# Modulation weights of the first norm in pairs of column blocks, inside the first chunk loop

### What does this kernel compute?

```python
mod_l = jnp.split((jax.nn.silu(c) @ ada_w[l] + ada_b[l])[:, None, :], N_MOD, axis=-1)
mod_c = jnp.split(jax.nn.silu(c_ctx) @ ada_w[l] + ada_b[l], N_MOD, axis=-1)
pl = modulate(rms_norm(xl, norm1_g[l]), mod_l[0], mod_l[1]) @ w_in[l]
pc = modulate(rms_norm(xc, norm1_g[l]), mod_c[0], mod_c[1]) @ w_in[l]
# rms_norm(x, g) = x * rsqrt(mean(x * x) + EPS) * g
# modulate(h, shift, scale) = h * (1 + scale) + shift
```

### Which lines change?

The eight start blocks of the modulation weights become 1024 rows by 256 columns. Pair `p` (0 to 3) is the block of shift and the block of scale for feature chunks `2p` and `2p + 1`. The load order becomes: pair 0, `w_in` blocks 0 and 1, pairs 1 to 3. Pair 0 is multiplied before the chunk loop, and pairs 1 to 3 between its products, so that a chunk waits for its own pair. The products of `w_in` block 0 and block 1 are no longer in strict order of chunks. The token norm's sums come from ScalarE, which squares the untransposed token rows with an accumulated output, and no longer from TensorE over squared chunks. VectorE alone copies the transposed chunks out of PSUM. The loads of the small weights of layer 0 wait for the last pair to be turned, as they did for the last of the two wholes, and three small constant loads move ahead of `w_in` block 2.

```diff
+        START_ORDER = [(0, 0), (0, 4), (0, N_ADA), (0, N_ADA + 1)] + [(0, 4 * v + p) for p in range(1, PAIRS) for v in range(2)]
-            order = quad(0) + quad(1) if l == 0 else []
+            order = START_ORDER if l == 0 else []
...
+                if bl == 0 and r < 2 * PAIRS:
+                    cols = r // PAIRS * D + r % PAIRS * BW
+                    sp.dma_start(raw_of(bl, r)[:, :, :], ada_w[bl][:, cols:cols + BW].rearrange("(k p) n -> p k n", p=P)).then_inc(landed(n)[0], 16)
...
 ScalarE, norm i == 0
-                    for k in range(0, KC, 2):
-                        act.activation(nsq_x[:, k, :], x_t[:, k, :], ACT.Square).then_inc(n_sqa, 1)
...
+                    act.wait_ge(s_xin, 64)
+                    for t in range(4):
+                        act.activation(sq_x[:, t, :], x_tok[t][:, :], ACT.Square, accum_out=col[:, 16 + t:17 + t]).then_inc(s_xsq, 1)
+                    act.wait_ge(s_xsq, 4)
+                    act.activation(col[:, 0:4], col[:, 16:20], ACT.Sqrt, bias=eps, scale=1.0 / D).then_inc(n_root, 1)
...
+                    if i == 0 and k % 2 == 0:
+                        if k < KC - 2:
+                            act.wait_ge(f_mod, k // 2 + 1)
+                        else:
+                            act.wait_ge(s_mod, 2)
...
 TensorE
+            def pair_rows(p):
+                if p >= 2:
+                    pe.wait_ge(f_row, p - 1)
+                for v in range(2):
+                    pe.wait_ge(*landed(raw_index(0, v * PAIRS + p)))
+                    for k in range(KC):
+                        g = k % 4
+                        ins = pe.matmul(bank[PAIR_BANK[p]][32 * g:32 * g + 32, v * BW:(v + 1) * BW], c_pad[:, k, :],
+                                        raw_of(0, v * PAIRS + p)[:, k, :], start=(k < 4), stop=(k >= 4), skip_group_check=True)
+                    ins.then_inc(f_mm if p < PAIRS - 1 else ada_mm, 1)
...
+                        ins = pe.matmul(bank[5][:, at_col:at_col + 2], mod_row[:, v, c * P:(c + 1) * P], strip_sum[:, 2, 0:2],
+                                        start=True, stop=True, skip_group_check=True)
...
+                    if n == 0 and l == 0:
+                        first_block(0)
+                        first_block(1)
+                        pair_rows(1)
+                        second_block(0)
+                        pair_turn(1)
+                        second_block(1)
+                        for p in (2, 3):
+                            first_block(2 * p - 2)
+                            pair_rows(p)
+                            first_block(2 * p - 1)
+                            pair_turn(p)
+                            second_block(2 * p - 2)
+                            second_block(2 * p - 1)
+                        first_block(6)
+                        first_block(7)
+                        second_block(6)
+                        ins = second_block(7)
...
 VectorE, first_norm
+                scaled(0)
+                scaled(1)
+                pair_rows(0)
+                pair_modulation(0)
+                split(0, N_ADA)
+                low(0)
+                scaled(2)
+                low(1)
+                scaled(3)
+                pair_rows(1)
+                split(0, N_ADA + 1)
+                pair_modulation(1)
+                for p in (2, 3):
+                    low(2 * p - 2)
+                    scaled(2 * p)
+                    pair_rows(p)
+                    low(2 * p - 1)
+                    scaled(2 * p + 1)
+                    pair_modulation(p)
+                split(0, N_ADA + HL - 1)
+                low(6)
+                low(7)
```

More of the change, by code:

```diff
@@ L217, in build @@
         nsq = N.sb("nsq", [P, 4, T])
-        nsq_x = nc.alloc_sbuf_tensor_at("nsq_x", [P, KC, T], F32, offset=area_at)
+        sq_x = nc.alloc_sbuf_tensor_at("sq_x", [P, 4, D], F32, offset=h_at + 4 * KC * T)
         nsq_t = nc.alloc_sbuf_tensor_at("nsq_t", [P, 2, KC, P], F32, offset=area_at)
@@ L265, in build @@
         pair_lo = [xg_lo, nc.alloc_sbuf_tensor_at("pair_lo", [P, KC, 2 * SLOTS], F32R, offset=h_at + 6 * KC * T)]
-        ada_first = [nc.alloc_sbuf_tensor_at(f"ada_first{i}", [P, KC, BW], F32, offset=h_at + 4 * KC * BW * i) for i in range(2)]
+        ada_first = [nc.alloc_sbuf_tensor_at(f"ada_first{i}", [P, KC, BW], F32, offset=ring_at + (HL * i + 2) * 4 * KC * BW) for i in range(2)]
         h_tok = [nc.alloc_sbuf_tensor_at(f"h_tok{i}", [P, 4, D], F32R, offset=h_at + 4 * KC * T * i) for i in range(2)]
@@ L299, in build @@
         s_ident = sem("s_ident")
-        s_const, s_vecin, s_xin, s_xevd = sem("s_const"), sem("s_vecin"), sem("s_xin"), sem("s_xevd")
+        s_const, s_vecin, s_xevd = sem("s_const"), sem("s_vecin"), sem("s_xevd")
+        s_xin, s_xsq = sem("s_xin"), sem("s_xsq")
+        f_mm, f_row, f_turn, f_mod = sem("f_mm"), sem("f_row"), sem("f_turn"), sem("f_mod")
         s_bcast = sem("s_bcast")
@@ L309, in build @@
         NORMS = 2 * DEPTH + 1
-        n_sqa, n_sqd, n_sum, n_root, n_rstd, n_bc, n_x, n_hi, n_lo = (sem(n) for n in (
-            "n_sqa", "n_sqd", "n_sum", "n_root", "n_rstd", "n_bc", "n_x", "n_hi", "n_lo"))
+        n_root, n_rstd, n_bc, n_x, n_hi, n_lo = (sem(n) for n in ("n_root", "n_rstd", "n_bc", "n_x", "n_hi", "n_lo"))
         n_sqc, n_suc, n_squ, n_suu = sem("n_sqc"), sem("n_suc"), sem("n_squ"), sem("n_suu")
@@ L397, in build @@
         SPLIT_FIRST = [{3: 4, 4: 5, 5: 6, 6: 7}, {}]
+        PAIRS = 4
+        START_ORDER = [(0, 0), (0, 4), (0, N_ADA), (0, N_ADA + 1)] + [(0, 4 * v + p) for p in range(1, PAIRS) for v in range(2)]
+        PAIR_BANK = [6, 4, 6, 4]
         ORDER = []
@@ L401, in build @@
             w_out_blocks = [(l, N_ADA + N_WIN + b) for b in range(N_WOUT)]
-            order = quad(0) + quad(1) if l == 0 else []
-            for n in range(N_WIN):
+            order = START_ORDER if l == 0 else []
+            for n in range(0 if l else 2, N_WIN):
                 order = order + [w_in_blocks[n]]
@@ L459, in build @@
         X_BANK = [4, 5, 6, 7, 1, 2, 4, 5]
-        START_BANK = [0, 3]
         FIRST_PART = [3, 1]
@@ L467, in build @@
         LOW_FIRST, LOW_LATER = [0, 3, 4, 5], [1, 2, 6, 7]
-        SPLIT_THIRD = 5
+        SPLIT_THIRD = [6, 5]
         SQUARE_AT = [0, 1, 2, 3, 1, 2, 3, 1]
@@ L623, in free_slot @@
                     bl, br = ORDER[l][p - RAW]
-                    if br < N_ADA:
+                    if bl == 0 and br < 2 * PAIRS:
+                        if br % PAIRS < PAIRS - 1:
+                            sp.wait_ge(f_mm, 2 * (br % PAIRS) + br // PAIRS + 1)
+                        else:
+                            sp.wait_ge(ada_mm, br // PAIRS + 1)
+                    elif br < N_ADA:
                         sp.wait_ge(ada_mm, bl * QUADS + br // 4 + 1)
@@ L633, in load_block @@
                 n = raw_index(bl, r)
+                if bl == 0 and r < 2 * PAIRS:
+                    cols = r // PAIRS * D + r % PAIRS * BW
+                    sp.dma_start(raw_of(bl, r)[:, :, :], ada_w[bl][:, cols:cols + BW].rearrange("(k p) n -> p k n", p=P)).then_inc(landed(n)[0], 16)
+                    return
                 if r < N_ADA:
@@ L650, in small_loads @@
                     sp.wait_ge(used, split_index(l, N_ADA))
[L651 to L655, removed]
+                sp.wait_ge(s_zero, l + 3)
                 sp.wait_ge(m_turn, 9 if l else 2)
@@ L680, in _ @@
                 for p in range(RAW, len(ORDER[l])):
+                    if l == 0 and p == len(START_ORDER):
+                        sp.dma_start(const[:, N_FIRST:N_CONST], a["const"][:, N_FIRST:N_CONST]).then_inc(s_const, 16)
+                        sp.dma_start(rw_in[:, :, :], a["router_w"].rearrange("(k p) e -> p k e", p=P)).then_inc(s_bcast, 16)
+                        sp.dma_start(rb_row[:, :], bass.AP(a["router_b"].tensor, 0, [[0, P], [1, E]])).then_inc(s_bcast, 16)
                     if p == ORDER[l].index((l, N_ADA + (4 if l else 3))):
@@ L805, in small_weights @@
                 pool.wait_ge(s_small, l * (16 * SMALL) + 16 * SMALL)
-                pool.wait_ge(s_xevd, 5)
+                pool.wait_ge(s_xevd, 1)
                 pool.wait_ge(s_const, 16)
@@ L824, in _ @@
             pool.memset(c_pad[:, :, :], 0.0).then_inc(s_zero, 1)
+            pool.wait_ge(s_ident, 16)
+            for s in range(2):
+                ins = pool.tensor_tensor(strip_sum[:, s, :], ident[:, 64 * s:64 * s + E], ident[:, 64 * s + 32:64 * s + 32 + E], ALU.add)
+            then(ins)
+            pool.tensor_tensor(strip_sum[:, 2, :], strip_sum[:, 0, :], strip_sum[:, 1, :], ALU.add).then_inc(s_zero, 1)
             small_weights(0)
@@ L863, in _ @@
                     pool.wait_ge(s_bcast, 32)
[L864 to L868, removed]
                 pool.wait_ge(s_mod, QUADS * l + 5)
@@ L1002, in norm @@
                 if i == 0:
-                    for k in range(0, KC, 2):
-                        act.activation(nsq_x[:, k, :], x_t[:, k, :], ACT.Square).then_inc(n_sqa, 1)
```

(163 more changed lines are left out.)

### Where does the old version spend its time?

How to read it: one execution, slowest core, us unless ns; L and a number is a source line. 1 busy time by engine, 2 the same in 40 slices (tenths; PEclk the granted TensorE clock), 3 DMA queues, 4 the chain that set the end, 5 groups by cost and what they waited for, 6 DMA issues and landing times.

```text
span 838.0 us, 13078 instructions
## 1 busy us (share of the span) xinstructions
PE 769.8 (92%) x4866; PEld 605.8 (72%) x4866; DVE 523.3 (62%) x770; ACT 470.9 (56%) x666; POOL 197.6 (24%) x182
## 2 busy tenths in 40 slices
PE   4799999999999888989999769999999799999995
PEld 3378867866687557878888546998679588888884
DVE  2354333359733638869889466661765768988885
ACT  3454221269613638768888447622863647777763
POOL 0104000630004038988941160205002000000000
PEclk9899899999999989999999979999999589999998
DMA  9993687863111198999998899731534039999942
GB/s 360 370 259 120 238 322 269 313 214 116 51 67 51 51 345 309 332 360 331 348 375 316 315 381 267 264 134 50 201 118 151 19 133 346 342 356 354 351 158 78
DMA packets 88259, 199.75 MB, mean 238 GB/s; under 512 B 19366, under 2 KB 45520, under 8 KB 88188
## 3 DMA queue, kind: packets, MB, share of 16 engines
q1 hardware_dynamic: 82816, 189.36, 63.6%
q0 software_dynamic: 4464, 8.05, 2.6%
q10 hardware_dynamic: 908, 1.42, 0.5%
HBM read 195.48 MB, written 11.53 MB: 247 GB/s over the span
## 4 chain that ended last, share of the span: by engine, by line
PE 70%; DVE 9%; issue 6%; ACT 5%; POOL 4%; DMA 4%; SPq 0%; ACTq 0%; DVEq 0%; POOLq 0%
PE bank L1388 14%; PE bank L1390 13%; PE bank L1389 13%; PE bank L1415 4%; PE bank L1556 3%; POOL onehot L891 2%; PE bank L1557 2%; PE bank L1558 2%; PE bank L1703 2%; DVE w_lo L2422 2%; PE bank L1729 2%; PE bank L1715 2%; ACT w_hi L1243 1%; PE bank L1999 1%; DMA y_rows<-y_sb,idx_row 1%
## 5 line engine op out<-in xcount | busy, mean ns | idle before, releaser
L2422 DVE TENSOR_TENSOR w_lo<-raw,w_hi 128x2048 fp32r<-128x2048 f32 x96 | 220.0, 2296 | 14.2 <-ACT w_hi L1243 13.5
L1243 ACT ACTIVATE w_hi<-raw 128x2048 fp32r<-128x2048 f32 x96 | 184.1, 1919 | 36.2 <-PE bank L1390 36.2
L1388 PE MATMUL bank<-h_hi,w_hi 128*128 128x512 f32 (+2 forms) x288 | 103.9, 361 | 7.7 <-DVE h_lo L2176 5.1
L1390 PE MATMUL bank<-h_hi,w_lo 128*128 128x512 f32 (+2 forms) x288 | 101.3, 352 | 0.0
L1389 PE MATMUL bank<-h_lo,w_hi 128*128 128x512 f32 (+2 forms) x288 | 101.3, 352 | 0.0
L1388 PE MATMUL bank<-w_hi,xg_hi 128*128 128x512 f32 x192 | 77.6, 404 | 0.0
L984 ACT ACTIVATE w_hi<-raw 128x2048 fp32r<-128x2048 f32 (+1 forms) x20 | 37.3, 1867 | 68.0 <-PE bank L1390 55.2
L1390 PE MATMUL bank<-w_hi,xg_lo 128*128 128x512 f32 x192 | 75.4, 393 | 0.0
L1389 PE MATMUL bank<-w_lo,xg_hi 128*128 128x512 f32 x192 | 75.3, 392 | 0.0
L2119 DVE TENSOR_TENSOR w_lo<-raw,w_hi 128x2048 fp32r<-128x2048 f32 (+1 forms) x20 | 45.0, 2250 | 45.6 <-ACT w_hi L984 45.4
L1388 PEld LDWEIGHTS bank<-h_hi,w_hi 128*128 128x128 f32 (+1 forms) x288 | 54.2, 188 | 17.7 <-issue 7.5
(11 more groups left out here) (335 smaller groups left out, 1552.9 us busy)
## 6 DMA issues: line engine op xcount, KB each, us to landing
raw<-in_ada_w SPq DMA_DIRECT2D x46, 1024.0 KB, 9.2
raw<-in_moe_w_gate SPq DMA_DIRECT2D x64, 512.0 KB, 5.4
raw<-in_moe_w_up SPq DMA_DIRECT2D x64, 512.0 KB, 6.5
raw<-in_moe_w_down SPq DMA_DIRECT2D x64, 512.0 KB, 5.6
raw<-in_w_in SPq DMA_DIRECT2D x14, 1024.0 KB, 11.2
raw<-in_w_out SPq DMA_DIRECT2D x8, 1024.0 KB, 6.6
ada_first<-in_ada_w SPq DMA_DIRECT2D x2, 1024.0 KB, 19.4
h_rows<-h_full SPq DMA_DIRECT2D x2, 1024.0 KB, 4.6
```

The source lines that it names most:

```text
L1243: act.activation(w_hi[slot][:, :, :], raw[q][:, :, :], ACT.Copy).then_inc(split_hi, 1)
L1388: pe.matmul(dst, w_hi_, x_hi_, start=first, stop=False)
L1390: return pe.matmul(dst, w_lo_, x_hi_, start=False, stop=last)
L2422: dve.tensor_tensor(w_lo[slot][:, :, :], raw[q][:, :, :], w_hi[slot][:, :, :].bitcast(F32), ALU.subtract).then_inc(split_lo, 1)
```

### How fast was the old version?

| what | value |
|---|---|
| time, median of 3 runs | 835.16 us (832.66 to 839.08) |
| span of the profiled execution | 838.0 us |
| TensorE (PE) busy | 769.8 us, 92% |
| VectorE (DVE) busy | 523.3 us, 62% |
| ScalarE (ACT) busy | 470.9 us, 56% |
| GpSimd (POOL) busy | 197.6 us, 24% |
| DMA moved | 199.75 MB, mean 238 GB/s |
| chain that ended last, share of PE | 70% |

### What was predicted before the run?

The prediction took the kernel to be bound there first by transfers, then by TensorE. A first product near 24.5 us and stages of 12, 19 and 6 us end the loop near 62, saving 3 us or so: 832 us, between 827 and 837.

### Faster or slower?

New time over old: 1.0042, so close to no change.

Over 20 runs each, the kernel takes 839.94 us (median, 834.37 to 845.15) with the change and 835.44 us (831.68 to 841.90) without it: a ratio of 1.0042, 95% interval 1.0023 to 1.0061. By the ratio the kernel is slower by some 3.5 us (1.9 to 5.1).

The account below looks back on a forecast made before the run.

Parts of the forecast that it names:

- The kernel is first bound by transfers there, so `w_in` blocks in front bring the first product forward by 14.5 us, to 24.5: Ahead of the chunk loop: with block 0 landing near 17 us and block 1 near 20, its first product comes 14.5 us earlier.
- Most of it is given back inside the loop, where a pair goes round three engines and VectorE holds a chunk's subtraction behind the next pair's copy: Chunk loop: chains of multiply, copy, turn, bias, modulate, round, subtract leave its end near 62 instead of 64.7 us.
- the stages of the loop (12, 19 and 6 us): Chunk loop: some 12 us for the first two chunks, 19 for the next two rounds, 6 for the last two chunks.
- The first two chunks take some 12 us: Start of the chunk loop: two chunks, cold and waiting for block 1's split, take some 12 us.
- The next two rounds take 19 us: Middle of the chunk loop: two rounds of two chunks each take 19 us together.
- the 9 us forecast for a round: Chunk loop: a round of two chunks takes about 9 us, where TensorE at full clock needs 5.5.
- A pair costs TensorE about 1 us: Chunk loop: TensorE's 48 further small matmuls cost about 1 us a pair, by the 1.93 us for 32.
- What the loop gains reaches the end: After the chunk loop: TensorE runs on unbroken, so the 3 us or so gained should reach the kernel's end.
- It ends slower if the gaps hold the clock at 0.50: Chunk loop, alternative case: 96 products of 0.43 us and the pairs end near 71 us, time 842 us; no separate chance given.

### Why was the prediction wrong?

The main cause of the measured outcome: the loop, which had been fed by weights and modulation that were complete, now has to make its modulation, and in it VectorE holds steps that are ready behind copies that wait for TensorE. That costs more than the earlier start gives. The first product came 13.1 us earlier and the loop took 16.7 us longer, so it ended at 68.25 instead of 64.69 us. Of those 16.7 us, 9.6 are more work on TensorE, some 8 of them for the three pairs, and 7.0 are longer waits, 5.45 of them from VectorE's order. The kernel is slower by 0.42% (0.23% to 0.61%). What tips the balance is VectorE's order: with only two steps of VectorE's program moved ahead of the copies that wait for a pair's products, those 5.45 us were gone, the loop ended at 61.63 us and the kernel was faster than before by 0.37% (0.07% to 0.67%).

- *The kernel is first bound by transfers there, so `w_in` blocks in front bring the first product forward by 14.5 us, to 24.5.* Right, and 1.4 us too much: it came at 25.90 us. Block 0 was there at 18.8 us rather than 17, but that is not what set the start, since its high part lay ready for 2 us. The token norm and pair 0 were to end near 21; pair 0's products did, at 20.6, but its turn, bias and gain lasted until about 22.9. Ahead of that the vectors' transposes now precede the tokens' and wait for their transfer until 10.38 us, where the token transposes had begun at 9.27. With the new norm alone, the loop began within 0.24 us of before, so without the new order of loads and the work by pairs the norm gains nothing at the start.
- *Most of it is given back inside the loop, where a pair goes round three engines and VectorE holds a chunk's subtraction behind the next pair's copy.* The mechanism was right. This is the step that failed, by its size: the stages of the loop (12, 19 and 6 us) add up to 37 us, and it took 42.35. TensorE's own work in it came to 34.73 us, so the sum left some 2.3 us for waits, and they took 7.62. With VectorE's order altered the waits were 2.17 us and the loop 35.58: the sum fits that kernel, and not the one that it was made for.
- *The first two chunks take some 12 us.* They took 15.5. VectorE copied pair 1's sums before it made the low part of block 1, so it idled 5.79 us and TensorE then waited 2.49 us; the forecast had a wait for block 1's split in it, but not that the split stands behind that copy. After that the loop stood 1.55 us for pair 1's own round trip. The 12 products of these chunks with block 0 ran at a granted clock of 0.50, at 0.43 us each, as many as in the kernel before.
- *The next two rounds take 19 us.* They took 10.4 and 10.8, of which 8.8 and 8.9 are TensorE's own work. A wait of 1.41 and of 1.55 us in them is the held subtraction; with the order changed the rounds took 8.9 and 9.2. That the 9 us forecast for a round fit the latter so well is in part luck: they were meant as 5.5 us of products, 1 us for the pair and the rest for waits, and it is the pair's true price that fills them.
- *A pair costs TensorE about 1 us.* It costs 1.93 us. The row of 32 instructions was read as two pairs; an fp32 matmul of this kind stands in the profile here as two instructions, so 32 is one pair of 16 matmuls. With its turn (0.8 us) a pair takes 2.7 us on TensorE, some 8 us in the loop for three. Before the change this work ran ahead of the loop, beside transfers that set the start anyway; in the loop it is paid in full. When the products of pairs 1 to 3 were made twice, the lag grew by 1.74 and 1.71 us at pairs 2 and 3, and the kernel was 0.87% slower than before.
- *What the loop gains reaches the end.* In sign it does, and it holds for a loss. The loop's end against before and the time against before were +3.56 us and +0.42% with the change, -3.06 us and -0.37% with VectorE's order altered, +7.34 us and +0.87% with the products doubled; 0.42% of 836 us is 3.5 us. But the agreement is closer than the evidence. The intervals of these times reach 1.6 to 3 us to either side, and by the next start of such products, some 37 us behind the loop, each of the three figures is 2 us lower: +1.5, -5.1 and +5.3 us. From the loop's end to there, the windows of the kernel before, then of the kernel after (stretch, length, busy times, granted clock, DMA share, GB/s):

```profile
64.69:103.90 39.21, 37.99 (x358) 34.25 (x359) 13.21 (x17) 12.89 (x17) 7.08 (x15) 0.91 0.47 167
68.25:105.42 37.17, 36.39 (x359) 32.64 (x357) 13.39 (x17) 12.04 (x15) 8.54 (x17) 0.95 0.73 221
```

The other two kernels with pairs took 37.15 and 37.18 us over this stretch. Three executions of kernels with pairs thus gain 2.0 us here, with a granted clock of 0.95 instead of 0.91; why, no run shows.
- *It ends slower if the gaps hold the clock at 0.50.* It ended slower without that: from 41.38 us on the loop ran at 1.00, gaps and all.

### What carries over to other kernels?

Work that ran beside the transfers which set the start hardly cost time here; the same work moved into the loop behind them was paid in full, so an earlier start must be weighed against all that it drags in (here 13.1 us against 16.7). Where a chain passes several times round engines that, as VectorE here, take their steps in the order written, look on each for a step that is ready and stands behind one that waits: two such steps made TensorE wait 5.45 us here, and moving them turned a loss of 0.42% into a gain of 0.37%. Before a price is read from a row, count what a row counts: the fp32 products of the pairs here stand as two instructions each. Before waits are priced, add up the engine's own work in the stage: here it took nearly all of the forecast.

### What did the runs show of the hardware?

Up to the first twelve products of the loop the three kernels with pairs run the same work on TensorE, yet its clock rose from 0.50 to 1.00 (products from 0.43 to 0.23 us apart) at about 28.6 us in one execution, 29.2 in another and after 31 in the third. It had stood at 1.00 until pair 0 was turned, and at 0.50 when products began again after a wait of 3.4 us. Begun within 0.2 us of one another, the first twelve products took 4.24 us (25.86 to 30.10), 4.47 (26.05 to 30.52) and 5.39 (25.90 to 31.29) until pair 1 began, so a loop's end in a single execution carries about 1 us of chance. The Trainium skill, on its page "TensorE: Matmul & The Clock Gate", Part 1, says that the engine is throttled by default, that activity releases it, and that the number of slow matmuls differs from run to run of one kernel. The traces agree: the clock rose while products ran, and 6, 7 and all 12 of the first twelve came at the slow pace.

Blocks of 256 columns (1 KiB a row) came in more slowly than blocks of 1024 columns (4 KiB a row). From the windows, first of the kernel before while it loaded the wide blocks, then of the kernel after while it loaded pairs:

```profile
18.80:25.80 7.00, 6.99 (x68) 2.97 (x72) 0.00 (x0) 0.99 (x2) 0.00 (x0) 0.58 1.03 411
25.90:28.90 3.00, 3.00 (x7) 2.42 (x8) 1.74 (x3) 1.86 (x2) 0.00 (x0) 0.50 1.10 349
```

The DMA share is 1.03 and 1.10, so the DMA engines were busy throughout, at 411 and 349 GB/s. The kernel after itself moved 410 GB/s from 47 to 53 us, while later wide blocks came in. That the row's length is the reason was not tested by a run of its own. It cost nothing measurable here, since no pair's products waited for their weights.
